# Splitting the steps of a gated recurrence where the engine changes, one level apart

### Which function is being tuned?

```python
def hgrn2_scan(q, v, z, lb, s0, reverse):
    f = lb + (1.0 - lb) * jax.nn.sigmoid(z.astype(jnp.float32))
    k = split_heads(1.0 - f, HG_HEADS)
    log_f = split_heads(jnp.log(f), HG_HEADS)
    ...
    o, s = gla_chunkwise(q, k, v, log_f, s0)
...
    q_c, v_c = split_heads(jax.nn.silu(pc[0]), HG_HEADS), split_heads(pc[1], HG_HEADS)
    ...
    ol_f, _ = hgrn2_scan(q_l, v_l, pl[3], lb_f, st_f, False)
    ol_b, _ = hgrn2_scan(q_l, v_l, pl[4], lb_b, st_b, True)

    def hgrn_out(o, g):
        return (rms_norm(o, hg_onorm).reshape(g.shape) * jax.nn.silu(g)).astype(g.dtype)
...
        ml = modulation(c[:, None, :], w_mod[l], b_mod[l])   # silu(c) @ w_mod + b_mod, D x 6D
```

### What was edited?

- Steps that went through several engines are split at each change of engine, and the parts stand in the plan one level apart: a gate is GateExp, GateClip, GateLog, GateDone; a beginning has 6 frames; an ending has 7, or 9 with the head's norm. A frame has a front, which stands ahead of the level's own piece, and a back, which stands behind it.
- An ending starts 2 levels earlier than before, while the unit's last levels are still in the pipeline, and two endings and a beginning may be under way at once.
- A modulation slab's last step on VectorE (ModGain) stands one piece later than TensorE's part of it.
- The filler's rate is worked out from the pieces that are to be placed (at least 1.0 a level), and the next head's f and q stand ahead of the modulation slabs, b, v and g behind them.
- PSUM banks of q and g stay taken until GateDone has been placed, and those of turns, outputs and head sums one frame longer.

The operations and their sizes are the same. The diff, cut to its core ("self" methods are those of Recurrent):

```diff
-                for u in uses:
+                for u in () if held else uses:
                     k.banks.give(u)
             chunk += 1
     yield Tail(piece)
...
+        gain.append(ModGain(l, s, use))
+        return [ModColumns(row, use, copied)]
+
+    def gains():
+        steps = gain[:]
+        gain.clear()
+        for step in steps:
+            k.banks.give(step.use)
+        return steps
 
     for i in range(n):
         slab, steps = take_slab(k, "mod")
         slab.done = k.banks.take()
-        piece += steps + [ModSlab(slab, slab.done)]
+        piece += gains() + steps + [ModSlab(slab, slab.done)]
         if pending:
             piece += columns(*pending)
         yield piece
         piece = [ModRow(slab.done, rows[i % 2], freed[i % 2])]
         k.banks.give(slab.done)
         pending = (i, rows[i % 2], slab.done)
-    yield Tail(piece + columns(*pending))
+    piece += columns(*pending)
+    yield Tail(piece + gains())
 
 
...
         second = place(k, f"b{l}_v1", AT_WORK + 86, [T2])
         self.v = [self.sets[0]["v"], second, self.sets[0]["v"], self.sets[1]["v"]]
-        self.v_free = [after] * HGH
+        self.v_free, self.gates = [after, after, None, None], []
         self.decays_free = []
...
+    def project(self, hc, names="fqbvg"):
+        k = self.k
+        if names[0] == "f":
+            self.heads.setdefault(hc, {"v": []})
+            if hc % 2 == 0:
+                self.heads[hc + 1] = {"v": []}
+        pieces = chain_of(self.part(hc, name) for name in names if name != "v" or hc % 2 == 0)
+        while True:
+            late = self.late_gates()
+            piece = next(pieces, None)
+            if piece is None:
+                break
+            yield type(piece)(late + piece)
+        while late or self.gates:
+            yield Tail(late) if not self.gates else late
+            late = self.late_gates()
+
+    def part(self, hc, name):
+
...
+        def keep(chunk, job):
+            ready[name] = [(k.on["gate_ready"], (self.l, hc, name))] if name in "fb" else [emptied(k, u) for u in job.uses]
+            assert free[name] is not None, (hc, name)
+            gate = GateOf(self, name, hc, buffers[name], job.uses, free[name])
+            free[name] = None
+            self.gates.append([GateClip(gate), GateLog(gate), GateDone(gate)])
+            return [GateExp(gate)]
...
+        if name == "v":
+            return project_tokens(k, "v", self.hx, [slice(i * P, (i + 1) * P) for i in range(ST + CT)], keep_v, 2)
+        return project(k, name, 1, self.hx, spans if name in "fb" else spans[0:self.sides], keep, held=name not in "fb")
+
+    def late_gates(self):
+
+        steps = [gate.pop(0) for gate in self.gates]
+        self.gates = [gate for gate in self.gates if gate]
+        for step in steps:
+            if isinstance(step, GateDone) and step.gate.name not in "fb":
+                for use in step.gate.uses:
+                    self.k.banks.give(use)
+        return steps
 
...
-        yield [Keys(self, u)]
-        yield [Floor(self, u)]
-        yield [LogSums(self, u)]
+        yield [Keys(self, u)], []
+        yield [], [Floor(self, u)]
         use = k.banks.take()
-        yield [SamePairs(self, u, use)]
+        yield [Logs(self, u)], [LogSums(self, u), SamePairs(self, u, use)]
         k.banks.give(use)
         u.masked, u.scored = use, [(k.on["gla_spread"], u.id)]
-        yield [LogKeys(self, u, use), SameMasked(self, u, use, self.near_free)]
-        self.near_free = self.near_free[1:] + [[(k.on["gla_spread"], u.id)]]
+        free, self.near_free = self.near_free, self.near_free[1:] + [[(k.on["gla_spread"], u.id)]]
+        yield [LogKeys(self, u, use)], [SameMasked(self, u, use, free)]
+        yield [], [KeySums(self, u)]
 
...
     def end(self, hc, d):
-        k, u = self.k, self.units.pop((hc, d))
+
+        k, u = self.k, self.units[hc, d]
         free = self.free[hc % 2]
         kd, after = self.ex.pop(0)
-        yield [EndGaps(self, u, kd, (after, self.decays_free))]
-        yield [EndDecays(self, u, kd)]
+        yield [EndGaps(self, u, kd, (after, self.decays_free))], []
+        groups = (range(0, 3), range(3, 6))
+        turned = [k.banks.take() for _ in groups]
+        yield [EndRest(self, u, kd)], [EndTurn(self, u, kd, group, use) for group, use in zip(groups, turned)]
+        kdt = u.keys[:].rearrange("p (n k) -> p n k", n=ST + CT)
+        copies = [copy_out(k, use, kdt[:, group[0]:group[-1] + 1, :].rearrange("p n k -> p (n k)"),
+                           k.bank[use.bank][:, 0:3 * P], after=[(k.on["gla_rest_exp"], u.id)] + u.scored)
+                  for group, use in zip(groups, turned)]
+        for use in turned:
+            k.banks.give(use)
+        self.ex.append((kd, [filled(k, turned[-1])]))
+        yield [], copies
         order = [4, 5, 0, 1, 2, 3] if d == 0 else [5, 4, 3, 2, 1, 0]
-        kdt = u.keys[:].rearrange("p (n k) -> p n k", n=ST + CT)
-        piece, turned = [], []
-        for group in (range(0, 3), range(3, 6)):
-            use = k.banks.take()
-            piece += [EndTurn(self, u, kd, group, use),
-                      copy_out(k, use, kdt[:, group[0]:group[-1] + 1, :].rearrange("p n k -> p (n k)"),
-                               k.bank[use.bank][:, 0:3 * P],
-                               after=[(k.on["gla_rest_exp"], u.id)] + u.scored)]
-            k.banks.give(use)
-            turned.append(use)
-        self.ex.append((kd, [filled(k, turned[-1])]))
-        yield piece
         sums = [k.banks.take(), k.banks.take()]
-        yield [EndSums(self, u, order, sums, turned)]
         self.keys_free[u.n] = [filled(k, sums[1])]
+        if d == 1:
+            free["q"] = [(k.on["gla_in_query"], u.id)]
+        yield [EndDecays(self, u)], [EndQueries(self, u), EndSums(self, u, order, sums, turned)]
         states, after = self.ex.pop(0)
-        step = EndStates(self, u, order, sums, states, after)
         for use in sums:
             k.banks.give(use)
         self.decays_free = [emptied(k, sums[1])]
-        yield [step]
-        piece = []
-        for i0, i1 in self.bank_tiles:
-            use = k.banks.take()
-            piece.append(EndOut(self, u, order, states, (i0, i1), use, sums))
+        yield [], [EndStates(self, u, order, sums, states, after)]
+        uses = [k.banks.take() for _ in self.bank_tiles]
+        self.ex.append((states, [filled(k, uses[-1])]))
+        self.scores_free[d] = free["fb"[d]] = [filled(k, uses[-1])]
+        if (hc, d) == (0, 1):
+            self.v_free[2] = [filled(k, uses[-1])]
+        yield [], [EndOut(self, u, order, states, tiles, use, sums) for tiles, use in zip(self.bank_tiles, uses)]
+        for use in uses:
             k.banks.give(use)
-        self.ex.append((states, [filled(k, use)]))
...
-        yield piece
+        yield [], [EndAdded(self, u, tiles, use) for tiles, use in zip(self.bank_tiles, uses)]
         if d == 0:
             return
-        free["q"] = [filled(k, use)]
-        if hc == 0:
-            self.v_free[2] = [filled(k, use)]
         buf, after = self.ex.pop(0)
         uses = [k.banks.take() for _ in range(self.sides)]
+        yield [HeadSquare(self, u, buf, after)], [HeadSums(self, u, buf, uses)]
         for use in uses:
             k.banks.give(use)
-        yield [HeadRoot(self, u, buf, uses, after)]
         self.ex.append((buf, [(k.on["gla_normed"], u.id)]))
         free["g"] = [(k.on["gla_normed"], u.id)]
-        yield [HeadOut(self, u, buf)]
+        yield [HeadRoot(self, u, buf, uses)], [HeadOut(self, u, buf)]
 
...
         stages = [self.decays, self.queries, self.pairs, self.masked]
 
-        def between(n):
-
-            begin = self.begin(*units[n + 1]) if n + 1 < len(units) else iter(())
-            end = None
-            for lv in range(LEVELS):
-                piece = list(next(begin, []))
-                if lv >= 2 and n:
-                    end = end or self.end(*units[n - 1])
-                    for _ in range(1 if lv < 4 else 2):
-                        piece += next(end, [])
-                yield piece
-
         def filler_of(hc):
-            yield from beside[hc]()
             if hc + 1 < HGH:
-                yield from self.project(hc + 1)
-
-        others, filler, owed = iter(()), iter(()), 0.0
+                yield from self.project(hc + 1, "fq")
+            yield from beside[hc][1]()
+            if hc + 1 < HGH:
+                yield from self.project(hc + 1, "bvg")
+
+        def advance(under_way):
+            frames = [next(one, ((), ())) for one in under_way]
+            return [step for front, _ in frames for step in front], [step for _, back in frames for step in back]
+
+        under_way, filler, owed, rate = [], iter(()), 0.0, 0.0
         for step, piece in enumerate(pipeline([(u, lv) for u in units for lv in range(LEVELS)], stages)):
+            n, lv = divmod(step, LEVELS)
+            if lv == 0:
```

(220 more changed lines are left out.)

5 lines of the change are left out of this document (1 added, 4 removed).

### Where does the old version spend its time?

One profiled execution on the slowest core, in us unless ns is written; L12 is line 12 of the kernel. 1 busy time (PEld: TensorE's weight loads), 2 busy tenths in 40 slices (PEclk: granted clock), 3 DMA queues, 4 the chain that ended last, 5 costly groups with the idle time before them and its releaser, 6 DMA issues. The chain is left out here.

```text
span 4107.7 us, 58958 instructions
## 1 busy us (share of the span) xinstructions
PE 3628.5 (88%) x24258; PEld 3000.3 (73%) x24258; DVE 1471.5 (36%) x2838; ACT 1448.4 (35%) x2532; POOL 1375.6 (33%) x1196
## 2 busy tenths in 40 slices
PE   8989999999899999887767668999997877569999
PEld 7767888887678888766556468888885666458887
DVE  3334422234344222424444445111133455533113
ACT  4344423343444233425333334211132444433222
POOL 3312444444124444211233232322322123333443
PEclk9999999999999999988778779999998988779999
DMA  3142322221423322110212321221211011112322
GB/s 122 51 135 82 103 93 93 86 94 54 137 83 100 106 93 85 66 42 16 75 63 63 104 72 31 67 66 56 70 52 64 26 34 32 37 42 67 98 92 72
DMA packets 308622, 300.18 MB, mean 73 GB/s; under 512 B 6730, under 2 KB 306052, under 8 KB 308100
## 3 DMA queue, kind: packets, MB, share of 16 engines
q1 hardware_dynamic: 307876, 296.15, 22.3%
q10 hardware_dynamic: 480, 0.26, 0.0%
HBM read 292.19 MB, written 2.10 MB: 72 GB/s over the span
## 5 line engine op out<-in xcount | busy, mean ns | idle before, releaser
L546 POOL TENSOR_TENSOR w_lo<-w_raw,w_hi 128x512 fp32r<-128x512 f32 (+1 forms) x912 | 1090.9, 1227 | 2106.1 <-ACT w_hi L186 2106.1
L708 PE MATMUL banks<-b_h,w_hi 128*128 128x512 f32 (+1 forms) x1728 | 626.3, 362 | 10.1 <-DVE b_h L2199 6.3
L709 PE MATMUL banks<-b_h,w_hi 128*128 128x512 f32 (+1 forms) x1728 | 612.7, 355 | 0.0
L710 PE MATMUL banks<-b_h,w_lo 128*128 128x512 f32 (+1 forms) x1728 | 609.2, 353 | 0.0
L186 ACT ACTIVATE w_hi<-w_raw 128x1024 fp32r<-128x1024 f32 (+1 forms) x472 | 420.4, 938 | 355.8 <-PE banks L710 277.9
L708 PE MATMUL banks<-a_h,w_hi 128*128 128x512 f32 (+1 forms) x1312 | 511.1, 390 | 4.2 <-POOL w_lo L546 4.2
L710 PE MATMUL banks<-a_h,w_lo 128*128 128x512 f32 (+1 forms) x1312 | 503.1, 383 | 0.0
L709 PE MATMUL banks<-a_h,w_hi 128*128 128x512 f32 (+1 forms) x1312 | 499.7, 381 | 0.0
L708 PEld LDWEIGHTS banks<-b_h,w_hi 128*128 128x128 f32 x1728 | 335.7, 194 | 64.8 <-ACT b_h L186 13.6
L710 PEld LDWEIGHTS banks<-b_h,w_lo 128*128 128x128 f32 x1728 | 335.9, 194 | 48.2
L709 PEld LDWEIGHTS banks<-b_h,w_hi 128*128 128x128 f32 x1728 | 336.0, 194 | 47.1 <-issue 1.5
(11 more groups left out here) (348 smaller groups left out, 6673.6 us busy)
## 6 DMA issues: line engine op xcount, KB each, us to landing
w_raw<-w_in SPq DMA_DIRECT2D x52, 1024.0 KB, 5.1
w_raw<-w_mod SPq DMA_DIRECT2D x48, 1024.0 KB, 5.2
w_raw<-w_up SPq DMA_DIRECT2D x44, 1024.0 KB, 5.1
w_raw<-w_ffn_in SPq DMA_DIRECT2D x40, 1024.0 KB, 5.1
w_raw<-w_down SPq DMA_DIRECT2D x16, 1024.0 KB, 5.2
w_raw<-w_in SPq DMA_DIRECT2D x32, 512.0 KB, 3.7
w_raw<-w_ffn_out SPq DMA_DIRECT2D x16, 768.0 KB, 4.8
w_raw<-w_ffn_out SPq DMA_DIRECT2D x16, 640.0 KB, 4.4
```

What stands on the lines that cost most here:

```text
L546: pool.engine.tensor_tensor(slab.home[1][:, flat], k.raw[slab.n % 2][:, flat], slab.home[0][:, flat].bitcast(F32), ALU.subtract).then_inc( ...
L708: nc.tensor.matmul(out, w_hi, x_hi, start=first, stop=False)
L709: nc.tensor.matmul(out, w_hi, x_lo, start=False, stop=False)
L710: return nc.tensor.matmul(out, w_lo, x_hi, start=False, stop=last)
```

### How fast was the old version?

| what | value |
|---|---|
| time, median of 3 | 4112.14 us (4101.0 to 4112.31) |
| the profiled execution's own time | 4108.97 us |
| its span | 4107.7 us |
| mean granted TensorE clock | 0.923 |
| TensorE matmul busy | 3628.5 us (88%) |
| VectorE busy | 1471.5 us (36%) |
| ScalarE busy | 1448.4 us (35%) |
| GpSimd busy | 1375.6 us (33%) |
| recurrence of the first layer (instructions of L3109) | about 1990 to 2440 us |
| recurrence of the last layer | about 3340 to 3660 us |

### What happened to the run time?

The edit saved 4.3% of the run time.

The changed kernel takes 3933.2 us (median of 4; 3928.91 to 3938.29) against 4112.23 us (4101.0 to 4118.92) for the kernel before. The ratio is 0.9568, with a 95% interval of 0.9542 to 0.9594. (Two corrections to what was said before: a beginning has 5 frames, not 6; and the 20.8 us at L3270, told as the wait for the outputs of the second half, are the copy of the forward direction's outputs.)

The account below looks back on a forecast made before the run. The prediction took the chain of levels, handed between engines in program order, to bound the recurrences. Of 125 us of VectorE waits, 60% or 75 us would come off: 4112 - 75 = 4037 us, range 3960 to 4100.

Parts of the forecast that it names:

- the chain of levels: Both recurrences: levels handed from engine to engine in program order bound the stretch; TensorE stands idle for 241.7 us.
- waits in the middle of endings, norms and modulation slabs: Both recurrences: VectorE's waits within such steps are taken away, 87.7 us in the first layer, 20.0 and 17.3 in the last.
- ScalarE's waits for GpSimd: Last layer's recurrence: 47.2 us stay, because GpSimd's weight splits stand in the same queue as the level's key gaps.
- The way to the other side: Recurrences: longer-held PSUM banks make TensorE wait or the drain grow, about +60 us, 4170 us; slower by over 0.3%: 0.08.
- the first term of the sum: Both recurrences: VectorE's waits that the split can take away, 125 us.
- a second term, the filler: Recurrences: the prediction gave no size for the filler's order and rate.
- five large rows of waits: VectorE: modulation columns 36.2, norm's root 30.7, first layer's outputs 20.8; last layer's norm and sum 20.0 and 17.3 us.
- smaller waits at gates and beginnings: Recurrences: further waits that come on top of the 125 us, given no size.
- The return of 60%: Recurrences: 60% of the 125 us comes off the end, 75 us; the rest turns into other waits.
- the reason given for the discount: Recurrences: not all of the 125 us lies on the path, since part overlaps TensorE's projections; no separate size.

### Why was the prediction right in direction and too small?

**The main cause.** The kernel became 179 us faster mainly because of the endings of the recurrence's units and the head norms, whose steps no longer hold up VectorE, and the levels behind it, while other engines do their part. With the endings and norms alone put back the changed kernel took 4035.3 us instead of 3933.2, 102 us of the 179; with the endings alone changed, the kernel took 3989.2 us, 124 us less than before. In these steps VectorE stood 187.5 us in the two recurrences before (waits for the outputs' matmuls, for the norm's root, for the exponential behind the query product, for the states) and 33.5 us after; with them put back it stood 185.1 us again. ScalarE's wait for VectorE's part of the levels fell from 235.3 to 92.1 us.

**What held.** The prediction said that neither recurrence is bound by one engine's work, but by the chain of levels, and that waits in the middle of endings, norms and modulation slabs are what goes. The work was the same, VectorE's busy time in the recurrences 340.6 and 334.2 us, and 177 of the 180 us between the two profiled spans came from there. It also said that ScalarE's waits for GpSimd would stay; GpSimd computes the low parts of TensorE's weights (the weight splits), and these stand ahead of the levels' gaps. They were 51.6 + 47.2 us before, 48.0 + 55.3 us after. The way to the other side that it named, TensorE waiting for PSUM banks (where its matmuls leave their results) or a longer drain behind the last unit, did not come: TensorE's idle time in the recurrences fell from 226 to 99 us, and from the last level's matmul to the first instruction on the mixer's result it was 19.3 and 18.2 us before, 18.4 and 14.1 us after.

**The step that failed** is the first term of the sum, "That is 125 us", the waits that the split can take away. It was mis-sized, and a second term, the filler, stood at nothing.
- The 125 us were five large rows of waits, and "smaller waits at gates and beginnings" were to come on top without a number. All rows of the steps that the change splits come to 323.9 us: 187.5 us at endings and norms, 35.3 at the modulation slabs, 27.8 at the beginnings and 73.3 at the gates. Of the endings' 187.5 us four of the five rows held 88.8, the fifth was the modulation's. Left out were mainly the ending's query product (20.2 + 18.6 us), the states (8.1 + 10.9 us), the turned copies (12.7 us) and one output row in each layer (12.9 and 14.9 us). Some of these rows, of the first layer before (query product twice, turned copies, states):

```profile
DVE b_u L766 <- PE banks L3200: 12.7, 2, 7.0
...
DVE b_r_b L3191 <- ACT b_r_b L186: 10.4, 4, 3.8
DVE b_r_f L3191 <- ACT b_r_f L186: 9.8, 4, 2.4
DVE b_u L3232 <- PE banks L3214: 8.1, 5, 2.0
```

- The filler's order and rate gave 34 us, which the prediction did not count at all.
- The return of 60% did not fail as a size. The 179 us are 55% of the 323.9 us, or 71% of the 250.6 us without the gates, whose waits hardly changed; with the endings alone changed, 124 us came off for the 187.5 us that stood there, 66%. Sixty per cent of 250.6 us would have been 150 us. That the share comes out near is partly luck: the 179 us hold the filler's 34 us too, and the reason given for the discount, waits that overlap TensorE's projections, was not tested.
- What a vanished wait returned is another ratio. Without the gates, the waits at the split steps fell from 250.6 to 49.8 us, by 201 us; 25 us of that came back as waits in the levels (42.6 to 67.9 us). VectorE's whole idle time in the recurrences fell by 171 us, and the stretches became shorter by 177 us. In a stretch in which an engine's work doesn't change, the idle time that it loses and the time that the stretch loses must nearly agree; that says where the time went, and only the runs with parts put back say why.

**Splitting and spreading.** Of the 102 us of the endings, some 40 came from placing one ending step a level instead of two: with whole steps spread so, the kernel took 3992.7 us. The other 60 us needed the split itself, the head norm's last two steps a level apart (that run left them together, with 48.1 us of waits), or the earlier start; these three were not told apart.

**The other parts.** With the filler's old order and rate the kernel took 34 us longer, and the first layer's recurrence 32 us of that. The old rate of 1.5 pieces a level had the 12 pieces beside the first head placed after 8 of its 14 levels (12 / 1.5) and left the rest bare; that this is the reason is argued, not shown. The beginnings and the modulation slabs gave some 20 us. Splitting the gates gave 18 us, although VectorE's waits at gates stayed (73.3 and 68.7 us): with the gates put back they rose to 84.7 us. The four put back one at a time add up to 175 of the 179 us; the endings alone (124 us) and the three others (73 us) make 197, so the parts overlap by some 20 us.

**What stays open.** The granted clock in the recurrences rose from 0.76 and 0.75 to 0.88 and 0.88, and the same matmuls took 50 us less there. It rose by and large as TensorE's idle time fell (0.81 and 0.79 with the endings put back, 0.84 and 0.81 with whole endings spread), so it was not tested how much of the 179 us the clock itself gave.

### What carries over to other kernels?

Where engines run a common plan in program order, a step that goes out to another engine and back holds up everything behind it: cut it where the engine changes and place the parts one period of the pipeline apart. To size such a change, add up all waits of the steps that are split, the small rows too, by the engine that stands. Here 324 us stood there and 179 us came off the time (55%), at the endings alone 124 of 187.5 us (66%), while TensorE had been busy for 68% of these stretches and VectorE for 48%. Part of a wait that goes turns up elsewhere, so price single parts by runs. Where steps can't be cut, one a period instead of two already brought 40% of the endings' gain.

### What did the runs show of the hardware?

A level's subtraction of 128x256 elements (L3127), with both inputs in SBUF, the core's memory beside PSUM, took 0.42 us on VectorE where GpSimd was only beginning, and 1.04 us in the middle of GpSimd's work. Of the changed kernel, first VectorE, then GpSimd:

```profile
3310.38 0.42 DVE L3127 TENSOR_TENSOR b_u<-b_r_f 128x256 f32<-128x256 f32 x1
...
3317.89 1.04 DVE L3127 TENSOR_TENSOR b_u<-b_r_b 128x256 f32<-128x256 f32 x1
```

```profile
3310.39 5.28 POOL L546 TENSOR_TENSOR w_lo<-w_raw,w_hi 128x512 fp32r<-128x512 f32 x4 [8.10 <-ACT w_hi L186]
3315.62 0.62 POOL L3117 TENSOR_TENSOR b_u<-b_r_f,b_u 128x256 f32<-128x256 f32 x1
...
3317.64 1.01 POOL L3029 TENSOR_SCALAR b_u<-b_r_f 128x768 f32<-128x768 f32 x1
```

The first began together with GpSimd's run, the second within it. The Trainium skill, SBUF — State Buffer, section "Who interferes with whom", says that a VectorE instruction with two SBUF inputs contends with a GpSimd instruction that reads SBUF, and that the order of issue decides which of the two is blocked. The two rows agree with it; no run here tested it alone, and not every such instruction was slow: a level's query product (L3145, 128x256, both inputs in SBUF) that began at 3322.26 us took 0.49 us, though a run of weight splits had begun on GpSimd at 3321.74 us. The same rows show the wait that is left: four weight splits (L546) hold GpSimd for 5.28 us, the level's gaps (L3117) stand behind them, and VectorE then waits 5.18 us for the exponential of that level:

```profile
3316.94 1.02 DVE L3145 TENSOR_TENSOR b_u<-b_u,b_r_q 128x256 f32<-128x256 f32 x1 [5.18 <-ACT b_u L186]
```

The Trainium skill, Perfetto Trace Analysis, section "Tensor Engine Instruction (MATMUL, LD_WEIGHTS)", calls the execution queues of ScalarE, VectorE and GpSimd strict FIFO, first in, first out. The timelines of this case agree: in the 5.51 us that VectorE stood at a head norm of the kernel before it did none of the level's work that the plan had behind it.
